# Loading each 1 MB block of weights as four loads of 32 partitions

### What does this kernel compute?

```python
for l in range(DEPTH):                       # DEPTH = 1, x: (1, 512, 1024) float32
    h = rmsnorm(x, norm_mix_pre[l])
    proj = h @ w_in[l]                       # RWKV | conv | attention | gates
    p_rwkv, p_conv, p_attn, p_gate = jnp.split(proj, IN_SPLITS, axis=-1)
    y_a = rwkv7_time_mix(p_rwkv, ...)        # 8 heads, chunked over all tokens
    y_b = short_conv_mix(p_conv, conv_w[l])
    y_c = dilated_attention_mix(p_attn)      # 3 groups of 4 heads
    g_a, g_b, g_c = jnp.split(jax.nn.sigmoid(p_gate), N_BRANCH, axis=-1)
    merged = (g_a * (y_a @ wb[:512]) + g_b * (y_b @ wb[512:1024]) + g_c * (y_c @ wb[1024:]))
    x = x + rmsnorm(merged @ w_out[l], norm_mix_post[l])
    h = rmsnorm(x, norm_ffn_pre[l])
    gate, up = jnp.split(h @ w_ffn_in[l], 2, axis=-1)    # D_FF = 2816
    x = x + rmsnorm((jax.nn.silu(gate) * up) @ w_ffn_out[l], norm_ffn_post[l])
```

### Which lines change?

Each load of a block becomes four loads, of partitions 0 to 31, 32 to 63, 64 to 95 and 96 to 127, on the same queue and with the same semaphore; TensorE waits for a count four times as high. The other loads (x_window, constants, parameters) stay. Source and target rows are the same.

```diff
+PIECES = 4
+PIECE = P // PIECES
@@
-        raw_turn = [16 * raw_of[:n + 1].count(raw_of[n]) for n in range(N_SLOTS)]
+        raw_turn = [16 * PIECES * raw_of[:n + 1].count(raw_of[n]) for n in range(N_SLOTS)]
@@
                 src = x_tok[:, slots[n][1]] if slots[n][0] == "px" else weights[n]
-                sp.dma_start(raws[raw_of[n]][:], src).then_inc(raw_loaded[raw_of[n]], 16)
+                for i in range(PIECES):
+                    r = slice(i * PIECE, (i + 1) * PIECE)
+                    sp.dma_start(raws[raw_of[n]][r], src[r]).then_inc(raw_loaded[raw_of[n]], 16)
```

### What does the profiler show before the change?

The page is one execution under the profiler, slowest core; times in us unless marked ns, Lnnn a source line. Parts: engine busy times, 40 slices in busy tenths (PEclk is TensorE's granted clock), DMA queues, the critical chain, the costliest instruction groups (busy, mean ns, idle before and its releaser), DMA issues.

```text
span 432.2 us, 14838 instructions; the slowest of 8 cores (421.8 to 432.2 us)
## 1 busy us (share of the span) xinstructions
PE 337.0 (78%) x6632; PEld 269.4 (62%) x6632; DVE 151.2 (35%) x353; ACT 116.6 (27%) x245; POOL 3.2 (1%) x10
## 2 busy tenths in 40 slices
PE   0599999989997989687886867777665765869992
PEld 0344444448776878577665766676564765868992
DVE  1542436444760486017363434205202300100113
ACT  3316386684033412173022300133002200000002
POOL 1000000001000000000000000000000000000000
PEclk9999999998996999699898997799878789889998
DMA  7999233047332327393529997589999999980000
GB/s 190 323 328 342 92 97 97 0 122 230 114 102 99 100 99 246 94 309 139 196 65 288 334 329 284 198 262 306 281 331 340 335 343 336 340 350 6 5 5 26
DMA packets 13038, 87.30 MB, mean 202 GB/s; under 512 B 1584, under 2 KB 1840, under 8 KB 2992
## 3 DMA queue, kind: packets, MB, share of 16 engines
q1 hardware_dynamic: 12672, 85.31, 60.0%
q0 software_dynamic: 304, 1.05, 0.7%
HBM read 86.09 MB, written 0.26 MB: 200 GB/s over the span
## 4 chain that ended last, share of the span: by engine, by line
PE 64%; issue 16%; DVE 10%; ACT 6%; DMA 2%; DVEq 0%; SPq 0%; ACTq 0%
PE ps L1244 25%; PE ps L1232 14%; PE ps L1249 5%; PE ps L1423 2%; DMA x_win<-x_window 2%; PE ps L1400 2%; PE ps L1266 1%; DVE tt L1085 1%; PE ps L1257 1%; PE ps L1455 1%; PE ps L1390 1%; PE ps L1334 1%; ACT uv L809 1%; DVE wt L1077 1%; PE ps L1314 1%
## 5 line engine op out<-in xcount | busy, mean ns | idle before, releaser
L1232 PE MATMUL ps<-xn,w_raw 128*128 128x512 f32 x144 | 65.5, 611 | 0.0
L1244 PE MATMUL ps<-xs_own,w_raw 128*64 128x64 f32 (+1 forms) x1024 | 42.4, 245 | 11.0 <-issue 8.8
L1232 PEld LDWEIGHTS ps<-xn,w_raw 128*128 128x128 f32 x144 | 27.9, 196 | 36.2 <-issue 36.2
L1244 PEld LDWEIGHTS ps<-xs_own,w_raw 128*64 128x64 f32 x1024 | 38.8, 158 | 13.4 <-issue 12.6
L1002 DVE TENSOR_TENSOR f_in<-ps,rstd 128x256 f32<-128x256 f32 x11 | 4.7, 425 | 62.6 <-PE ps L1244 62.6
L709 ACT ACTIVATE f_silu<-f_in 128x128 f32<-128x128 f32 x11 | 3.4, 311 | 71.1 <-DVE f_in L1002 71.1
L1085 DVE TENSOR_TENSOR tt<-tt,ps 64x128 f32<-64x128 f32 (+1 forms) x48 | 13.8, 287 | 23.6 <-PE ps L1423 23.2
L1244 PE MATMUL ps<-z,w_raw 128*64 128x64 f32 x512 | 19.0, 236 | 3.0 <-issue 3.0
L1244 PEld LDWEIGHTS ps<-z,w_raw 128*64 128x64 f32 x512 | 18.2, 151 | 3.1 <-issue 3.1
L1423 PE MATMUL ps<-qb,wt 64*64 64x32 f32 x512 | 12.1, 229 | 8.8 <-issue 6.0
L1105 DVE TENSOR_TENSOR state<-state,ps 128x256 f32<-128x256 f32 x7 | 3.0, 422 | 45.3 <-PE ps L1455 45.3
(11 more groups left out here) (249 smaller groups left out, 586.2 us busy)
## 6 DMA issues: line engine op xcount, KB each, us to landing
w_raw<-weights SPq DMA_DIRECT2D x43, 1024.0 KB, 9.1
w_raw_rwkv<-weights SPq DMA_DIRECT2D x12, 1024.0 KB, 12.4
w_raw_xn<-weights SPq DMA_DIRECT2D x6, 1024.0 KB, 12.4
w_raw_att<-weights SPq DMA_DIRECT2D x6, 1024.0 KB, 12.5
x_win<-x_window SPq DMA_DIRECT2D x4, 512.0 KB, 8.2
w_raw_beside<-weights SPq DMA_DIRECT2D x2, 1024.0 KB, 30.2
w_raw_tmp<-weights SPq DMA_DIRECT2D x2, 1024.0 KB, 9.8
w_raw_mix<-weights SPq DMA_DIRECT2D x2, 1024.0 KB, 11.0
```

The source lines that it names most:

```text
L1232: ins = t_.matmul(ps[:, bank(u), 0:many], w[:, c:c + P], given, start=(k == 0), stop=(k == KT - 1))
L1244: ins = t_.matmul(ps[r, bank(u), a * width:(a + 1) * width], w[:, c + r.start:c + r.stop], given, start=(p == first_of_unit[u]), stop=True ...
```

### How long did it take before?

| | |
|---|---|
| time, median of 3 runs | 436.25 us (433.12 to 437.05) |
| the profiled execution | 433.72 us, span of the slowest core 432.2 us |
| spans of the cores | 421.8 to 432.2 us |
| PE busy | 337.0 us (78%) |
| PEld busy | 269.4 us (62%) |
| DVE, ACT busy | 151.2 us (35%), 116.6 us (27%) |
| loads on SyncE's queue | 85.31 MB in 12672 packets, 60.0% of 16 transfer engines |
| chain that ended last | PE 64%, issue 16%, DVE 10%, ACT 6%, DMA 2% |

### What was predicted before the run?

The prediction took the weights' transfer rate to bound the late stretch: 51 MB at 240 GB/s take 213 us in place of 164, 49 us more, the rest costing nothing, giving 485 us, 8 times in 10 between 437 and 508.

### What happened to the run time?

Slower: a run takes 14.4% more time than it did.

| | before | after |
|---|---|---|
| time, median | 436.25 us (433.12 to 437.05) | 499.51 us (494.69 to 499.61) |
| ratio to before, 95% interval | | 1.144 (1.134 to 1.155) |
| span of the slowest core | 432.2 us | 493.2 us |
| spans of the cores | 421.8 to 432.2 us | 485.4 to 493.2 us |
| chain: PE, issue | 64%, 16% | 63%, 21% |

A forecast was written before the change was run, and what follows sets the result against it.

The forecast's parts named there:

- Transfers set the time of the late stages: From 325 to 390 us: transfer engines 0.96 busy at 336 GB/s, PE working 43 of 65 us, so the weights' rate sets time.
- Four issues fit in the time of 1 MB: On the weights' load queue: four issues take 1.3 to 2.2 us, within the 3.1 us per MB at 336 GB/s.
- The rate of a load of 32 partitions: Late weight loads, 226 to 390 us: between 336 GB/s and half; 240 taken, so 51 MB cost 49 us more.
- the early part cost nothing: From 45 to 90 us the DMA share is 0.25, so the rate of the weights does not set the time there.
- the 42 us after the last load only shift: The 42 us after 390 us have almost no transfers and were to move later without changing length.
- two thirds of the bytes: Claim that two thirds of the kernel's bytes move late; some 51 MB from 226 to 390 us.
- The sum by the port map of the Trainium skill alone: Late loads: 32 partitions reach 8 of 16 ports, 218 GB/s, an estimated 70 us more, 506 us.
- The way to no loss: Late loads: queue always holds the next piece, engines drift apart, 336 GB/s stays, 437 us; within 1% given 0.22.

### Why was the prediction right, and which term was mis-sized?

**The cause.** A load that stays within the lower or the upper 64 partitions of SBUF moves at about two thirds of the rate: 221 to 237 GB/s in stretches where the queue is full, while loads that reach over all 128 with the same rows of 8 KB had 322 to 336. The change made every load of weights such a load, and the time went from 436.25 to 499.51 us, ratio 1.144 (1.134 to 1.155). With four loads of every fourth partition, which differ from the change only in which 32 partitions (and rows of the block in HBM) go together, the kernel took 431.18 us against 437.85 us, at 322 GB/s. With two loads of 64 neighbours it took 508.24 us at 224 GB/s, and with every second partition within a half 493.32 us at 231 GB/s. So neither small loads nor neighbours are the cause, but the half. That it is the half in SBUF and not that of the block in HBM was not tested by a run of its own; it rests on two blocks whose rows lie twice as far apart in HBM and which lost about as much (71 us of engine time for each MB in place of 48, where the weights had 72 in place of 46).

By the Trainium skill, "SBUF — State Buffer", Door 1, partitions 0 to 63 lie on 8 of 16 ports and 64 to 127 on the other 8, which at 27.2 GB/s each is an estimated 218 GB/s for one half. The runs agree with the map and nearly with the figure: the changed kernel had 221 GB/s from 300 to 440 us, 227 from 350 to 450 us and 237 from 24 to 45 us, always a little above the estimate. Loads of the two halves in turn gave 241 GB/s, which would follow if some engines write into one half while others write into the other; that was not seen directly.

**Transfers set the time of the late stages: right.** The prediction took 325 to 390 us, at a share of 0.96 and 336 GB/s, as the stretch where the rate of the weights is the time. After the change the transfer engines were as busy (1.02 from 350 to 450 us) at 227 GB/s, and PE worked 61 of 100 us in place of 43 of 65. The delay grew through the filled recurrence and the feed-forward layer (21.7 us near the end of the recurrence, 34.5 us at the sums of the first post-norm, 61 us at those of the last) and no further in the last 6 us, where nothing is loaded.

**Four issues fit in the time of 1 MB: right.** The prediction had 1.3 to 2.2 us for four; standing alone they took 1.7 us, and 1 MB took 4.6 us. In the kernel with every fourth partition the same four issues at 3.3 us per MB cost nothing that shows. Nor did the 3744 added small packets, which that kernel has as well.

**The rate of a load of 32 partitions: this term was mis-sized.** The prediction bounded it between the old rate and half of it, 336 and 168 GB/s, and took 240, which gave 213 us in place of 164 for the last 51 MB: 49 us more and 485 us. The rate measured was 221 to 227 GB/s there, and the 51 MB took 229 us at 223 GB/s in place of 165, 64 us more, where the time grew by 63. That these two agree so well is partly luck, as two smaller terms that the prediction put at nothing cancel. It had the early part cost nothing: from 20 to 45 us PE fell from 25.0 to 22.2 us busy, and the late transfers began 4 us later. And it had the 42 us after the last load only shift: they shrank to 35, as fewer products were left (880 matmuls against 1086). Its "two thirds of the bytes" are 51 of 87 MB, or 59%; the sum used the 51. The sum by the port map of the Trainium skill alone, 70 us more and 506 us, erred by 7 us to the other side, as the 218 GB/s are a little below what was measured.

**The way to no loss: wrong, but not empty.** It was that the queue always holds the next piece and engines drift apart, so that the old rate stays. In the changed kernel a third of the rate was gone all the same. A part of such a drift may exist: with the lower and the upper half taking turns in the queue the rate was 241 GB/s and the kernel took 478.32 us (one run) in place of 499.51. But that gave back 6% of the rate, not the third that was lost.

**A slower clock is a follower here.** TensorE's granted clock was 0.74 from 350 to 450 us, where 325 to 390 us before had 0.86, and PE's busy time rose from 337.0 to 361.3 us. PE is waiting 39 of those 100 us, so that its slower matmuls mostly fill time in which the next block has not landed. On the chain that ended last PE's part grew all the same, from about 277 to 311 us, and "issue" from 69 to 104 us (worked out from the shares of the spans). What speaks against the clock as the cause is the kernel with every fourth partition: its slowest core was granted 0.874 on the mean, near the 0.865 of the changed kernel, with PE busy for 349.0 us, and its span was 429.6 us in place of 493.2. What the clock adds to the 63 us was not measured by itself.

### What carries over to other kernels?

A load split by partitions should not be split into blocks of neighbours: split it by columns (445.48 us here with rows of 2 KB) or take every fourth partition (431.18 us), or leave it whole. Other strides over both halves were not tried. In a profile the sign is a DMA share near 1 at two thirds of the rate that whole loads had; a share near 1 alone doesn't say that the transfers are as fast as they can be. What such a loss costs is the bytes of the stretch in which the queue hardly ever empties, over the new rate, less the time that they took before: here 51 of the 87 MB, 229 us less 165.

### What had not been expected

- Two loads of 64 partitions were no better than four of 32: 508.24 us against 499.51 us, 224 against 227 GB/s. Fewer and larger pieces gain nothing as long as each stays in one half.
- Four loads of every fourth partition came out slightly faster than the single load of 128, ratio 0.985 (0.973 to 0.996). Its rate from 325 to 390 us was no higher (322 against 336 GB/s), so the gain doesn't come from there; its cause was not looked for and stays open.
- The order of the same four loads was worth 21 us (478.32 us in one run) at 241 in place of 227 GB/s. For the last 51 MB these rates make about 13 us; where the others come from was not looked for.
